# Reordering the six branch-output products of a two-layer trunk, with new homes for the first experts' weights

## Chip, cores and metric

One core of one Trainium2 chip. The metric is the device time of one launch in microseconds (us), lower is better. Engines: PE is TensorE, DVE is VectorE, ACT is ScalarE, SP is SyncE, which here does nothing but issue transfers.

## What is computed

Two identical layers over 256 tokens of width 1024, float32. The part of the reference that matters here:

```python
ret = retention(rq, rk, rv, rg)                    # 256 x 2048
att = dsa_attention(aq, ak, av, iq, ik, iw)        # 256 x 1024
merged = sigmoid(gr) * (ret @ w_ret_o) + sigmoid(ga) * (att @ w_dsa_o)
mix = merged @ w_out
h = layer_norm(alpha * x + mix)
x = layer_norm(alpha * h + hierarchical_moe(h))    # 32 experts, w_gate, w_up, w_down each
```

In each layer the mixer reads one input projection, `w_ret_o`, `w_dsa_o` and `w_out`; then all 32 experts' weights are streamed (6.3 MB for one expert) and applied to the tokens routed to them.

## The kernel before

**The stream of mixer tiles.** Weights of the mixer come as 28 tiles, nearly all of 2 MB (128 partitions x 4096 floats). Their order is `STREAM`: 20 input tiles, then `OUT_TILES` = dsa0, dsa1, ret00, ret01, ret10, ret11, out0, out1, numbers 20 to 27. `ret01` is the upper half of the inner dimension for output columns 0 to 511, `ret10` the lower half for columns 512 to 1023. SP loads tile i when the PE begins tile i-2 (`tile_used`). Every tile is split into a high and a low part, each of reduced precision: ACT copies the high part (`split_high`, L1321), DVE subtracts to get the low part (`split_low`, L1818), and the PE adds three products (high x high, low x high, high x low) for each product wanted. The output tiles 20 to 25 are computed transposed by `turned` (L734), the last of them by `turned_by_halves` (L742, products at L754), which does the first half of the inner dimension for all four blocks and then the second, so that half of the weights' place comes free in the middle of the tile.

**Places.** `ring` has six slots of 2 MB: raw tiles and their low parts in slots 0 to 2, high parts in slots 3 and 4, and slot 5 for `x_low` and `att_low`. A slot is two units of 1 MB, so ring units are numbered 0 to 11; unit 10 is `x_low`, unit 11 `att_low`. `ret_high` lies in `qk`, `ret_low` in `rg`, `att_high` in `aqT`; the retention gates and then the sum lie in `h` (`grT`), the attention gates in the first half of `rv` (`gaT`). The merged sum's high part is written over `att_high`, its low part over `x_high`.

**The first four experts.** Their weights are 24 units of 1 MB, loaded while the mixer still runs. `EARLY` lists (unit, home, tile): the unit is issued right behind that tile's load. `FIRST` lists (unit, home, what frees it) and is worked through in order by SP after the last tile, out1. SP waits for one entry's semaphore before it looks at the next. The semaphores: `ret11` fires in the middle of tile 25; `mid` at the first product with `w_out`, tile 26 (L793); `out00`, `out10`, `out01`, `out11` at four later products of `out_and_logits` (L821), of which `out01` is the first product of the router's logits (L813); `x1` and `x0` in the gathering of rows after that. Then SP loads experts 4 to 7, 2 MB at a time, as the first four release places, and so on in groups of four.

**The work after each product.** For dsa0 and dsa1 DVE multiplies the attention gates by the product (L2163), for each retention half it multiplies the retention gates (`gated`, L1801). `merge(n)` (L1807) adds the two for half n of the channels, ACT copies the high part (L1392), `merged_rest` (L1814) makes the low part and lets the PE go on. `fold_norm` and `centre_router` prepare the router's weights in between; PE's product for them stands at the start of ret00. PSUM is handed out in four groups in the order of `JOBS`; a job waits until the one four places earlier is free.

Of the kernel before, what the change touches and what calls it, by code (L numbers as in the profile page):

```python
# [15 lines left out]
P = 128  # L16
SEQ, D = 256, 1024
# [9 lines left out]
KC = D // P  # L27
# [30 lines left out]
IN_TILES += [(f"rv{i}", COL["rv"] + i * NB, NB) for i in range(1, 4)]  # L58
IN_TILES += [(f"{n}{i}", COL[n] + i * NB, NB) for n in ("rg", "gr", "ga")
             for i in range(SIZES[n] // NB)]  # L60
OUT_TILES = ["dsa0", "dsa1", "ret00", "ret01", "ret10", "ret11", "out0", "out1"]
WIDTH = [w for _, _, w in IN_TILES] + [NB] * len(OUT_TILES)
STREAM = {n: i for i, n in enumerate([n for n, _, _ in IN_TILES] + OUT_TILES)}
LAST = len(STREAM) - 1
# [6 lines left out]

EARLY = [(10, "spare0", "rg0"), (11, "spare1", "rg0"), (23, "table", "gr0"), (16, "rv1", "dsa0"),
         (2, 10, "ret00"), (1, "stage", "ret01"), (3, 11, "ret10"), (18, "rg0", "out1"),
         (22, "qk0", "out1")]
FIRST = [(6, 2, "ret11"), (0, "qk1", "mid"), (7, 3, ""), (19, "rg1", ""), (17, "rv0", "rv"),
         (8, 4, "out00"), (12, 6, ""), (4, 0, "out10"), (14, 8, ""), (9, 5, "out01"),
         (13, 7, ""), (5, 1, "out11"), (15, 9, ""), (20, "x1", "x1"), (21, "x0", "x0")]
GATE_PART = {2: (0, 0), 3: (0, 1), 0: (2, 0), 1: (2, 1), 4: (4, 0), 5: (4, 1), 6: (6, 0), 7: (6, 1)}  # L80
GATE_UNIT = {part: u for u, part in GATE_PART.items()}
FIRST_HOME = {u: home for u, home, _ in EARLY + FIRST}
# [9 lines left out]

JOBS = """XT0a XT1a Prv0a Pkav Pkbv Prq0v TIa TKa Paq0v IX0v IX1v Prq1v Taq0a Paq1v IX2v IX3v Prk0v
Taq1a Prk1v Prv1a RS0v Prv2a AS0v RS1v Prv3a AT0a AS1v Prg0a AO0a AT1a AS2v Prg1a AO1a AT2a AS3v
Prg2a AO2a AT3a RY0v Prg3a AO3a RY1v Pgr0a RT0a RY2v Pgr1a RT1a RY3v Pga0a RT2a Pga1a RT3a DO0v DO1v
RO0xv RO0yv RO1xv RO1yv OUT0v OUT1v HT0a RLv""".split()
JOB = {j[:-1]: n for n, j in enumerate(JOBS)}
READER = {j[:-1]: j[-1] for j in JOBS}
GROUPS = 4
# [3 lines left out]
RW = 8 + NE  # L103
# [60 lines left out]
def build(nc, x_in, w_in, w_ret_o, w_dsa_o, w_out, ln1_g, ln1_b, w_gate, w_up, w_down, ln2_g,  # L164
# [6 lines left out]
    with ctx:  # L171
# [3 lines left out]
        def sem(name):  # L175
            return ctx.enter_context(nc.semaphore(name))
# [65 lines left out]
        ret_high = split("ret_high", qk, 0, [P, 4 * RH, SEQ])  # L242
        ret_low = split("ret_low", rg, 0, [P, 4 * RH, SEQ])

        merged_high, merged_low = att_high, x_high


        rg_flat = rg[:, :, :, :].rearrange("p a t n -> p (a t n)")
# [91 lines left out]
        params_full_v, params_full_a = sem("params_full_v"), sem("params_full_a")  # L340
        params_copied = sem("params_copied")
        outside_in = {name: sem(f"{name}_in") for name in OUTSIDE}
        mid_free, rv_free = sem("mid_free"), sem("rv_free")
        ret_used = sem("ret_used")
        out_used = {(half, n): sem(f"out_used{half}{n}") for half in range(2) for n in range(2)}
        x0_free, x1_free = sem("x0_free"), sem("x1_free")
        att_ready, ret_ready = sem("att_ready"), sem("ret_ready")
# [84 lines left out]
        def _(sp):  # L432
# [58 lines left out]
            for l in range(DEPTH):  # L491
                for name, i in STREAM.items():
# [37 lines left out]
                    for u, home, at_tile in EARLY:  # L530
                        if at_tile == name:
                            if home == "table":
                                sp.wait_ge(table_free, 1).then_inc(table_free, -1)
                            if home == "stage":
                                sp.wait_ge(stage_free, 1).then_inc(stage_free, -1)
                            load_first(l * NE, u)

                frees = dict(ret11=ret_used, mid=mid_free, rv=rv_free, x0=x0_free, x1=x1_free,
                             out00=out_used[0, 0], out10=out_used[0, 1],
                             out01=out_used[1, 0], out11=out_used[1, 1])  # L540
                for u, home, free in FIRST:
# [51 lines left out]
        def _(pe):  # L593
# [127 lines left out]
            def turned(tile, outs, xs, start=True, stop=True, done={}, first={}):  # L721

                i = STREAM[tile]
                wh, wl = parts(i)
                for b, out in enumerate(outs):
                    if b in first:
                        pe.wait_ge(first[b], 1).then_inc(first[b], -1)
                    for k in range(KC):
                        if b == 0:
                            arrived_low(i, k)  # L730
                        xh, xl = (v[:, k, :] for v in xs)
                        c = slice(b * P, (b + 1) * P)
                        for m, (a, v) in enumerate(((wh, xh), (wl, xh), (wh, xl))):
                            mm = nc.tensor.matmul(out, a[:, k, c], v,  # L734
                                                  start=(start and k == 0 and m == 0),
                                                  stop=(stop and k == KC - 1 and m == 2))
                            if b == 0 and k == 0:
                                give_back(i, mm, m)
                    if b in done:
                        finish(done[b], mm)  # L740

            def turned_by_halves(tile, outs, xs, done):  # L742

                i = STREAM[tile]
                wh, wl = parts(i)
                for half in range(2):
                    for b, out in enumerate(outs):
                        for k in range(half * KC // 2, (half + 1) * KC // 2):
                            if b == 0:
                                arrived_low(i, k)  # L750
                            xh, xl = (v[:, k, :] for v in xs)
                            c = slice(b * P, (b + 1) * P)
                            for m, (a, v) in enumerate(((wh, xh), (wl, xh), (wh, xl))):
                                mm = nc.tensor.matmul(out, a[:, k, c], v, start=False,  # L754
                                                      stop=(k == KC - 1 and m == 2))
                                if b == 0 and k == 0:
                                    give_back(i, mm, m)
                                if b == 0 and k == KC // 2 and m < 2:
                                    mm.then_inc(ret_used if m else high_used, 1)
                        if half == 1 and b in done:  # L760
                            finish(done[b], mm)

            def four(name):
                v = begin(name).rearrange("p b c -> p (b c)")
                return [v[:, b * SEQ:(b + 1) * SEQ] for b in range(4)]
# [1 line left out]
            def project_turned(tile):  # L767
                turned(tile, four("P" + tile), (x_high, x_low), done={3: "P" + tile})

            def outputs(n):  # L770

                x, y = begin(f"RO{n}x"), begin(f"RO{n}y")
                outs = [x[:, 0, 0:SEQ], x[:, 1, 0:SEQ], y[:, 0, 0:SEQ], y[:, 1, 0:SEQ]]
                if n == 0:
                    pe.wait_ge(columns_ready, 1).then_inc(columns_ready, -1)
                    nc.tensor.matmul(y[:, 1, 0:2 * RW], table("ones"), column_sums,
                                     start=True, stop=True).then_inc(columns_full, 1)
                turned(f"ret{n}0", outs, [v[:, 0:KC, :] for v in (ret_high, ret_low)], stop=False,
                       first={3: gw_ready} if n == 0 else {})
                upper = [v[:, KC:, :] for v in (ret_high, ret_low)]  # L780
                done = {1: f"RO{n}x", 3: f"RO{n}y"}
                if n == 0:
                    turned(f"ret{n}1", outs, upper, start=False, done=done)
                else:
                    turned_by_halves(f"ret{n}1", outs, upper, done)

            def out_block(out, t, n, terms, columns=slice(0, NB), began=None):

# [431 lines left out]
            for l in range(DEPTH):  # L1220
# [47 lines left out]
                project_turned("ga1")  # L1268
                turn_retention(3)
                for n in range(2):  # L1270
                    turned(f"dsa{n}", four(f"DO{n}"), (att_high, att_low), done={3: f"DO{n}"})
                copied("RT3", "RO0x")
                for n in range(2):
                    outputs(n)
                count_and_gather(out_and_logits())
                experts(first=True, tiles=first_quad, landed=first_in)
                pe.wait_ge(npass_pe, 1).then_inc(npass_pe, -1)
# [299 lines left out]
        def _(dve):  # L1577
# [220 lines left out]
            def gated(name, c):  # L1798

                ps = take(name)  # L1800
                step(V.tensor_tensor(grT[:, c:c + 2, :], grT[:, c:c + 2, :], ps[:, :, 0:SEQ],  # L1801
                                     ALU.mult))

            def merge(n):

# [114 lines left out]

            def centre_router():

                ps = banks("RO0y")[:, 1, 0:2 * RW]
                dve.wait_ge(columns_full, 1).then_inc(columns_full, -1)
                dve.wait_ge(rb_in, 16).then_inc(rb_in, -16)
                V.tensor_tensor(added, ps[:, RW:], rb[:, :], ALU.add)
                V.scalar_tensor_tensor(out=gw, in0=ps[:, 0:RW].unsqueeze(1).broadcast_to((P, KC, RW)),
                                       scalar=-1.0 / D, in1=gw, op0=ALU.mult, op1=ALU.add
                                       ).then_inc(gw_ready, 1)
# [155 lines left out]
            for l in range(DEPTH):  # L2085
# [71 lines left out]
                retained_low(3)  # L2157
                split_low(21)
                dve.wait_ge(gates_in, 4).then_inc(gates_in, -4)
                for n in range(2):  # L2160
                    ps = take(f"DO{n}").rearrange("p b (a s) -> p (b a) s", s=SEQ)
                    c = slice(4 * n, 4 * n + 4)
                    step(V.tensor_tensor(gaT[:, c, :], gaT[:, c, :], ps, ALU.mult))  # L2163
                    free(f"DO{n}")
                    split_low(22 + n)
                    if n == 0:
                        fold_norm()
                centre_router()
                split_low(24)
                gated("RO0x", 0)  # L2170
                free("RO0x")
                gated("RO0y", 2)
                free("RO0y")
                merge(0)
                split_low(25)
                merged_rest(0)
                split_low(LAST - 1)
                split_low(LAST, (0,))
                gated("RO1x", 4)
                free("RO1x")  # L2180
                gated("RO1y", 6)
                free("RO1y")
                merge(1)
                dve.sem_inc(rv_free, 1)
                split_low(LAST, (1,))
                merged_rest(1)

# [76 lines left out]
```

## Time and profile before

| | |
|---|---|
| median of 3 runs (lowest to highest) | 1599.76 us (1599.19 to 1600.12) |
| span of the profiled execution | 1597.9 us |
| median less that span | 1.9 us |
| PE busy | 1302.9 us, 82% |
| DVE busy | 619.6 us, 39% |
| ACT busy | 394.1 us, 25% |
| transfers | 524.60 MB, mean 328 GB/s |
| layer 1's stretches start after layer 0's by | 792.87 us |

Only one profiled execution is shown. The median stands 1.9 us above its span, which holds the first to the last instruction. The chain of waits that the profile follows back from the end is two pieces long and tells nothing here; what bounds each stretch is read from the windows and the order of issue instead. "Issue" rows of SP are the moments at which a transfer was given to the queue, not those at which it landed.

### The profile page before, as it was taken

The numbers are of one execution on the slowest core, as the hardware profiler recorded it, in microseconds if no ns is written. First come the engines' busy times: TensorE is split into PE (matmuls) and PEld (weight loads), VectorE is DVE, ScalarE is ACT, GpSimd is POOL, SyncE is SP. The second block draws the span as 40 slices with busy tenths as digits, with TensorE's granted clock in tenths as the row PEclk, the third lists the DMA queues.
The fourth block names the chain that finished last, engine by engine and source line by source line (L and its number), as shares of the span: only waits on it lengthen the run. The fifth ranks groups of instructions, "written<-read, shape, count | busy, mean of one in ns | idle before, by whom it ended". The sixth has DMA issues, their size and how long they took to land. (4 is left out here: it accounts for less than half of the span.)

```text
span 1597.9 us, 21422 instructions
## 1 busy us (share of the span) xinstructions
PE 1302.9 (82%) x8690; PEld 882.5 (55%) x8690; DVE 619.6 (39%) x1065; ACT 394.1 (25%) x458; POOL 0.2 (0%) x4
## 2 busy tenths in 40 slices
PE   9999999999756656657799999999997556556667
PEld 8998889995312212212298988899943122212212
DVE  6788676655100100100287876865541001000102
ACT  3334734333100000001143357343320000000011
POOL 0000000000000000000000000000000000000000
PEclk9999999999978877878899999999999778788779
DMA  8455446689999999999964454366999999999996
GB/s 305 166 194 190 163 159 216 246 351 424 426 429 427 428 428 427 428 427 428 404 223 164 159 211 170 121 247 233 397 427 426 427 424 428 425 429 427 429 425 276
DMA packets 98903, 524.60 MB, mean 328 GB/s; under 512 B 5504, under 2 KB 9984, under 8 KB 71184
## 3 DMA queue, kind: packets, MB, share of 16 engines
q1 hardware_dynamic: 98080, 523.10, 81.3%
q8 instruction: 51, 0.84, 0.2%
q10 hardware_dynamic: 752, 0.50, 0.1%
q14 instruction: 20, 0.16, 0.0%
HBM read 522.53 MB, written 1.05 MB: 328 GB/s over the span
## 5 line engine op out<-in xcount | busy, mean ns | idle before, releaser
L1057 PE MATMUL psum<-ring,aqT 128*32 128x512 f32 x1440 | 261.9, 707 | 114.0 <-PEq L1045 114.0
L1823 DVE TENSOR_TENSOR w_low<-ring,w_high 128x2048 fp32r<-128x2048 f32 (+2 forms) x108 | 239.8, 2260 | 70.8 <-DVEq L1822 69.4
L1331 ACT ACTIVATE w_high<-ring 128x2048 fp32r<-128x2048 f32 (+2 forms) x108 | 198.7, 1887 | 194.8 <-ACTq L1327 178.4
L1057 PE MATMUL psum<-spare,aqT 128*32 128x512 f32 x256 | 131.0, 701 | 96.3 <-PEq L1158 96.3
L2059 DVE TENSOR_TENSOR qk<-psum,qk 128x512 f32<-128x512 f32 x16 | 11.1, 692 | 481.6 <-DVEq L2058 481.6
L1057 PEld LDWEIGHTS psum<-ring,aqT 128*32 128x32 f32 x1440 | 66.9, 128 | 213.2 <-issue 213.2
L1057 PE MATMUL psum<-rv,tmp 128*32 128x512 f32 x240 | 123.1, 703 | 69.8 <-PEq L1185 69.8
L734 PE MATMUL psum<-x_high,w_high 128*128 128x256 f32 x512 | 146.8, 287 | 0.0
L734 PE MATMUL psum<-x_high,w_low 128*128 128x256 f32 x512 | 143.3, 280 | 0.0
L734 PE MATMUL psum<-x_low,w_high 128*128 128x256 f32 x512 | 143.2, 280 | 0.0
L637 PE MATMUL psum<-w_high,x_high 128*128 128x512 f32 (+2 forms) x352 | 138.7, 394 | 0.0
L637 PE MATMUL psum<-w_high,x_low 128*128 128x512 f32 (+2 forms) x352 | 136.3, 387 | 0.0
L637 PE MATMUL psum<-w_low,x_high 128*128 128x512 f32 (+2 forms) x352 | 135.7, 385 | 0.0
L1057 PEld LDWEIGHTS psum<-spare,aqT 128*32 128x32 f32 x256 | 29.4, 126 | 185.5 <-issue 185.5
L1057 PE MATMUL psum<-rg,tmp 128*32 128x512 f32 x240 | 123.3, 704 | 0.0
L1057 PE MATMUL psum<-x_xT,tmp 128*32 128x512 f32 x240 | 123.3, 704 | 0.0
L1057 PE MATMUL psum<-ring,tmp 128*32 128x512 f32 x208 | 116.0, 721 | 0.0
L1057 PEld LDWEIGHTS psum<-rv,tmp 128*32 128x32 f32 x240 | 27.7, 127 | 146.9 <-issue 146.9
L734 PEld LDWEIGHTS psum<-x_high,w_high 128*128 128x128 f32 x512 | 96.3, 188 | 2.8 <-issue 2.8
L734 PEld LDWEIGHTS psum<-x_high,w_low 128*128 128x128 f32 x512 | 96.9, 189 | 1.4 <-issue 1.4
L734 PEld LDWEIGHTS psum<-x_low,w_high 128*128 128x128 f32 x512 | 96.0, 187 | 0.0
L2072 DVE TENSOR_TENSOR qk<-qk,psum 128x512 f32<-128x512 f32 x16 | 17.2, 1077 | 184.8 <-DVEq L2070 184.8
(285 smaller groups left out, 2301.4 us busy)
## 6 DMA issues: line engine op xcount, KB each, us to landing
ring<-in_w_gate_dram SPq DMA_DIRECT2D x56, 2048.0 KB, 33.0
ring<-in_w_in_dram SPq DMA_DIRECT2D x34, 2048.0 KB, 7.9
ring<-in_w_up_dram SPq DMA_DIRECT2D x28, 2048.0 KB, 21.8
spare<-in_w_up_dram SPq DMA_DIRECT2D x14, 2048.0 KB, 14.3
rv<-in_w_down_dram SPq DMA_DIRECT2D x12, 2048.0 KB, 31.1
rg<-in_w_down_dram SPq DMA_DIRECT2D x12, 2048.0 KB, 35.5
x_xT<-in_w_down_dram SPq DMA_DIRECT2D x12, 2048.0 KB, 39.9
ring<-in_w_down_dram SPq DMA_DIRECT2D x12, 2048.0 KB, 29.0
```

The costliest lines, as they stand in the source:

```text
L637: mm = nc.tensor.matmul(ps[:, t, 0:w], a, b[:, k, :], start=(k == 0 and m == 0), stop=(k == KC - 1 and m == 2))
L734: mm = nc.tensor.matmul(out, a[:, k, c], v, start=(start and k == 0 and m == 0), stop=(stop and k == KC - 1 and m == 2))
L1057: mm = nc.tensor.matmul(bank[s, :], lhs[:, c, s], w[:, k, n * NB:(n + 1) * NB], start=(c == 0), stop=(c == chunks - 1))
L1331: nc.scalar.activation(half_tile(high, i % HIGH, w, b), half_tile(ring, i % RAW, w, b), ACT.Copy).then_inc(high_ready, 1)
L1823: V.tensor_tensor(half_tile(low, i % RAW, w, b), half_tile(ring, i % RAW, w, b), half_tile(high, i % HIGH, w, b).bitcast(f32), ALU.subtrac ...
L2059: loop_step(V.tensor_tensor(msig, bank_g, msig, ALU.mult))
L2072: V.tensor_tensor(hid.rearrange("p (j q) -> p j q", j=FC), msig.rearrange("p (q j) -> p j q", j=FC), bank_u.rearrange("p (q j) -> p j q", ...
```

## The change

The four retention tiles come first, then the two attention tiles. So ret00 to ret11 are tiles 20 to 23, dsa0 and dsa1 tiles 24 and 25, and dsa1 is now the one computed by halves. The router's small product moves from the start of ret00 to the start of ret10 (the same place in the tile count). The merged sum's high part no longer goes over `att_high` but over the attention gates in `rv`. The homes of all 24 units stay the same; when they are issued changes:

```diff
-OUT_TILES = ["dsa0", "dsa1", "ret00", "ret01", "ret10", "ret11", "out0", "out1"]
+OUT_TILES = ["ret00", "ret01", "ret10", "ret11", "dsa0", "dsa1", "out0", "out1"]
...
-EARLY = [(10, "spare0", "rg0"), (11, "spare1", "rg0"), (23, "table", "gr0"), (16, "rv1", "dsa0"),
-         (2, 10, "ret00"), (1, "stage", "ret01"), (3, 11, "ret10"), (18, "rg0", "out1"),
-         (22, "qk0", "out1")]
-FIRST = [(6, 2, "ret11"), (0, "qk1", "mid"), (7, 3, ""), (19, "rg1", ""), (17, "rv0", "rv"),
-         (8, 4, "out00"), (12, 6, ""), (4, 0, "out10"), (14, 8, ""), (9, 5, "out01"),
-         (13, 7, ""), (5, 1, "out11"), (15, 9, ""), (20, "x1", "x1"), (21, "x0", "x0")]
+EARLY = [(10, "spare0", "rg0"), (11, "spare1", "rg0"), (23, "table", "gr0"), (16, "rv1", "ret00"),
+         (2, 10, "ret10"), (1, "stage", "ret11"), (18, "rg0", "dsa1"), (22, "qk0", "dsa1"),
+         (0, "qk1", "out0"), (19, "rg1", "out0")]
+FIRST = [(6, 2, "dsa1"), (3, 11, "mid"), (7, 3, ""), (8, 4, "out00"), (12, 6, ""),
+         (4, 0, "out10"), (14, 8, ""), (9, 5, "out01"), (13, 7, ""), (5, 1, "out11"),
+         (15, 9, ""), (17, "rv0", ""), (20, "x1", "x1"), (21, "x0", "x0")]
...
-RO0xv RO0yv RO1xv RO1yv OUT0v OUT1v HT0a RLv
+RO0xv RO0yv RO1xv RO1yv DO0v DO1v OUT0v OUT1v HT0a RLv     (DO0, DO1 were ahead of RO0x)
...
-        merged_high, merged_low = att_high, x_high
+        merged_high, merged_low = split("merged_high", rv, 0, [P, KC, SEQ]), x_high
```

On DVE the end of the mixer now reads:

```diff
+                fold_norm()
+                split_low(22)
+                gated("RO0x", 0)
+                gated("RO0y", 2)
+                split_low(23)
                 centre_router()
                 split_low(24)
-                gated("RO0x", 0)
-                free("RO0x")
-                gated("RO0y", 2)
-                free("RO0y")
+                gated("RO1x", 4)
+                gated("RO1y", 6)
+                split_low(25)
+                gated_attention(slice(0, 4), take("DO0"))
+                free("DO0")
                 merge(0)
-                split_low(25)
                 merged_rest(0)
                 split_low(LAST - 1)
                 split_low(LAST, (0,))
-                gated("RO1x", 4)
-                free("RO1x")
-                gated("RO1y", 6)
-                free("RO1y")
+                for b in range(2):
+                    gated_attention(slice(4 + 2 * b, 6 + 2 * b), take("DO1")[:, b:b + 1, :])
+                free("DO1")
                 merge(1)
-                dve.sem_inc(rv_free, 1)
                 split_low(LAST, (1,))
                 merged_rest(1)
```

and on the PE:

```diff
-                    turned(f"dsa{n}", four(f"DO{n}"), (att_high, att_low), done={3: f"DO{n}"})
-                copied("RT3", "RO0x")
+                    retained_outputs(n)       # waits for RT3's copy between ret00 and ret01
                 for n in range(2):
-                    outputs(n)
+                    attended_outputs(n)       # dsa0 whole, dsa1 by halves
```

ACT's order is unchanged: it splits tiles up to 25, waits for merge(0) and copies its high part, then splits tiles 26 and 27.

## Rows read from the trace of the kernel before

**Rows 1.** The page: GB/s in 40 equal slices of the span.

```profile
GB/s 305 166 194 190 163 159 216 246 351 424 426 429 427 428 428 427 428 427 428 404 223 164 159 211 170 121 247 233 397 427 426 427 424 428 425 429 427 429 425 276
```

**Rows 2.** Windows: busy time of each engine, PE clock, DMA share, GB/s.

```profile
303.20:325.60 22.40, 22.40 (x194) 22.40 (x193) 12.63 (x8) 8.38 (x5) 0.00 (x0) 1.00 0.53 189
...
440.00:760.00 320.00, 195.52 (x1314) 72.97 (x1306) 21.52 (x55) 24.64 (x49) 0.00 (x0) 0.80 1.01 428
```

**Rows 3.** Timeline of SP's issues in layer 0: start, duration, what.

```profile
303.22 0.37 SPq L524 DMA_DIRECT2D ring<-in_w_ret_o_dram  x1
314.42 11.57 SPq L524 DMA_DIRECT2D ring<-in_w_out_dram  x2
...
331.36 0.38 SPq L451 DMA_DIRECT2D ring<-in_w_gate_dram  x1
336.95 0.38 SPq L451 DMA_DIRECT2D qk<-in_w_gate_dram  x1
...
342.54 0.80 SPq L453 DMA_DIRECT2D ring<-in_w_up_dram  x2
348.17 0.38 SPq L451 DMA_DIRECT2D ring<-in_w_gate_dram  x1
...
357.48 0.80 SPq L453 DMA_DIRECT2D ring<-in_w_up_dram  x2
...
362.51 0.38 SPq L451 DMA_DIRECT2D ring<-in_w_gate_dram  x1
...
365.03 4.54 SPq L453 DMA_DIRECT2D x_xT<-in_w_down_dram  x2
371.87 10.15 SPq L461 DMA_DIRECT2D ring<-in_w_gate_dram  x4
```

**Rows 4.** Windows of transfers issued into an empty queue.

```profile
303.22:307.72 4.50, 4.50 (x41) 4.50 (x40) 2.29 (x2) 3.72 (x2) 0.00 (x0) 1.00 0.73 237
314.42:318.92 4.50, 4.50 (x41) 4.50 (x40) 4.09 (x4) 4.35 (x3) 0.00 (x0) 1.00 0.72 252
...
303.00:304.00 1.00, 1.00 (x11) 1.00 (x10) 0.00 (x0) 0.63 (x1) 0.00 (x0) 1.00 0.00 0
...
317.00:318.00 1.00, 1.00 (x11) 1.00 (x10) 1.00 (x1) 1.00 (x1) 0.00 (x0) 1.00 1.05 408
```

**Rows 5.** Windows up to and after the release out01, both layers.

```profile
325.62:357.48 31.86, 31.86 (x204) 28.35 (x202) 17.43 (x23) 10.04 (x8) 0.00 (x0) 1.00 0.98 390
357.48:377.35 19.87, 19.75 (x177) 14.81 (x180) 12.03 (x58) 10.68 (x16) 0.00 (x0) 1.00 1.03 423
...
1118.00:1150.35 32.35, 32.35 (x208) 28.84 (x206) 17.42 (x23) 10.04 (x8) 0.00 (x0) 1.00 0.96 385
```

**Rows 6.** Transfer issued at 369.25: KB, us from issue to landing.

```profile
x_xT<-in_w_down_dram SPq DMA_DIRECT2D x1, 1024.0 KB, 8.1
```

**Rows 7.** Timeline of DVE, ACT and PE at the mixer's end.

```profile
315.20 1.23 DVE L1807 TENSOR_TENSOR h<-h,rv 128x1024 f32<-128x1024 f32 x1
...
327.83 4.50 DVE L1823 TENSOR_TENSOR w_low<-ring,w_high 128x2048 fp32r<-128x2048 f32 x2 [5.52 <-DVEq L1822]
335.66 2.29 DVE L1823 TENSOR_TENSOR w_low<-ring,w_high 128x2048 fp32r<-128x2048 f32 x1 [3.33 <-DVEq L1822]
...
343.42 1.22 DVE L1814 TENSOR_TENSOR x_high<-h,att_high 128x1024 fp32r<-128x1024 f32 x1
...
318.19 1.04 ACT L1392 ACTIVATE att_high<-h 128x1024 fp32r<-128x1024 f32 x1
325.77 3.72 ACT L1331 ACTIVATE w_high<-ring 128x2048 fp32r<-128x2048 f32 x2 [6.54 <-ACTq L1327]
333.60 1.92 ACT L1331 ACTIVATE w_high<-ring 128x2048 fp32r<-128x2048 f32 x1 [4.11 <-ACTq L1330]
...
336.45 0.39 PE L793 MATMUL psum<-w_high,att_high 128*128 128x512 f32 x1
...
347.68 0.40 PE L793 MATMUL psum<-w_high,att_high 128*128 128x512 f32 x1
```

More of the change, by code:

```diff
@@ L94 @@
 Taq1a Prk1v Prv1a RS0v Prv2a AS0v RS1v Prv3a AT0a AS1v Prg0a AO0a AT1a AS2v Prg1a AO1a AT2a AS3v
-Prg2a AO2a AT3a RY0v Prg3a AO3a RY1v Pgr0a RT0a RY2v Pgr1a RT1a RY3v Pga0a RT2a Pga1a RT3a DO0v DO1v
-RO0xv RO0yv RO1xv RO1yv OUT0v OUT1v HT0a RLv""".split()
+Prg2a AO2a AT3a RY0v Prg3a AO3a RY1v Pgr0a RT0a RY2v Pgr1a RT1a RY3v Pga0a RT2a Pga1a RT3a RO0xv RO0yv
+RO1xv RO1yv DO0v DO1v OUT0v OUT1v HT0a RLv""".split()
 JOB = {j[:-1]: n for n, j in enumerate(JOBS)}
@@ L342, in build @@
         outside_in = {name: sem(f"{name}_in") for name in OUTSIDE}
-        mid_free, rv_free = sem("mid_free"), sem("rv_free")
-        ret_used = sem("ret_used")
+        mid_free = sem("mid_free")
+        dsa_used = sem("dsa_used")
         out_used = {(half, n): sem(f"out_used{half}{n}") for half in range(2) for n in range(2)}
@@ L536, in _ @@
                             load_first(l * NE, u)
-                frees = dict(ret11=ret_used, mid=mid_free, rv=rv_free, x0=x0_free, x1=x1_free,
+                frees = dict(dsa1=dsa_used, mid=mid_free, x0=x0_free, x1=x1_free,
                              out00=out_used[0, 0], out10=out_used[0, 1],
@@ L753, in turned_by_halves @@
                             for m, (a, v) in enumerate(((wh, xh), (wl, xh), (wh, xl))):
-                                mm = nc.tensor.matmul(out, a[:, k, c], v, start=False,
-                                                      stop=(k == KC - 1 and m == 2))
+                                mm = nc.tensor.matmul(out, a[:, k, c], v,
+                                                      start=(b % 2 == 0 and k == 0 and m == 0),
+                                                      stop=(k == KC - 1 and m == 2),
+                                                      skip_group_check=True)
                                 if b == 0 and k == 0:
@@ L758, in turned_by_halves @@
                                 if b == 0 and k == KC // 2 and m < 2:
-                                    mm.then_inc(ret_used if m else high_used, 1)
+                                    mm.then_inc(dsa_used if m else high_used, 1)
                         if half == 1 and b in done:
@@ L768, in project_turned, with retained_outputs @@
                 turned(tile, four("P" + tile), (x_high, x_low), done={3: "P" + tile})
-            def outputs(n):
+            def retained_outputs(n):
                 x, y = begin(f"RO{n}x"), begin(f"RO{n}y")
                 outs = [x[:, 0, 0:SEQ], x[:, 1, 0:SEQ], y[:, 0, 0:SEQ], y[:, 1, 0:SEQ]]
-                if n == 0:
+                if n == 1:
                     pe.wait_ge(columns_ready, 1).then_inc(columns_ready, -1)
@@ L778, in outputs, with attended_outputs @@
                 turned(f"ret{n}0", outs, [v[:, 0:KC, :] for v in (ret_high, ret_low)], stop=False,
-                       first={3: gw_ready} if n == 0 else {})
-                upper = [v[:, KC:, :] for v in (ret_high, ret_low)]
-                done = {1: f"RO{n}x", 3: f"RO{n}y"}
+                       first={3: gw_ready} if n == 1 else {})
                 if n == 0:
-                    turned(f"ret{n}1", outs, upper, start=False, done=done)
-                else:
-                    turned_by_halves(f"ret{n}1", outs, upper, done)
+                    copied("RT3", "RO0x")
+                turned(f"ret{n}1", outs, [v[:, KC:, :] for v in (ret_high, ret_low)], start=False,
+                       done={1: f"RO{n}x", 3: f"RO{n}y"})
+            def attended_outputs(n):
+                outs = four(f"DO{n}")
+                if n == 0:
+                    turned("dsa0", outs, (att_high, att_low), done={3: "DO0"})
+                    return
+                turned_by_halves("dsa1", outs, (att_high, att_low), {1: "DO1", 3: "DO1"})
             def out_block(out, t, n, terms, columns=slice(0, NB), began=None):
@@ L1802, in gated, with gated_attention @@
                                      ALU.mult))
+                free(name)
+            def gated_attention(c, ps):
+                ps = ps.rearrange("p b (a s) -> p (b a) s", s=SEQ)
+                step(V.tensor_tensor(gaT[:, c, :], gaT[:, c, :], ps, ALU.mult))
             def merge(n):
@@ L1921, in centre_router @@
             def centre_router():
-                ps = banks("RO0y")[:, 1, 0:2 * RW]
+                ps = banks("RO1y")[:, 1, 0:2 * RW]
                 dve.wait_ge(columns_full, 1).then_inc(columns_full, -1)
@@ L2159, in _ @@
                 dve.wait_ge(gates_in, 4).then_inc(gates_in, -4)
[L2160 to L2167, printed above, removed]
+                fold_norm()
[3 more added lines that the diff above has]
+                split_low(23)
                 centre_router()
                 split_low(24)
-                gated("RO0x", 0)
-                free("RO0x")
-                gated("RO0y", 2)
-                free("RO0y")
+                gated("RO1x", 4)
[3 more added lines that the diff above has]
+                free("DO0")
                 merge(0)
-                split_low(25)
                 merged_rest(0)
```

## The prediction

> **What bounds the kernel now.** I read the page's row of GB/s first [rows 1]. It shows two layers, each with a stretch at 120 to 250 GB/s (the mixer) and one that stands at 424 to 429 GB/s to the layer's end (the experts). A window inside the second says that nothing but the transfers is full there: 428 GB/s and a DMA share of 1.01, with PE busy 195.5 of 320 us [rows 2]. So an experts' stretch ends when its last byte comes, and a layer's time is the moment at which the stream of transfers becomes unbroken, plus the bytes left by then, over the rate. In the mixer it is the other way round: from 303.2 to 325.6 PE is busy for all of 22.40 us while the queue moves 189 GB/s [rows 2]. The mixer's end is PE's, and idle time of the queue in it is only worth something if bytes of the experts are put there.
>
> The seam is at out1, the last mixer tile, issued at about 325.62 (the second of the pair that starts at 314.42 and lasts to 325.99) [rows 3]. From there until 357.48 the queue moves 390 GB/s with its start-up included, and 423 GB/s after it [rows 5]: from out1 on the stream is unbroken. It is fed by SP's list, whose releases are moments of PE's work: 331.36, 336.95 (mid), 342.54 (out00), 348.17 (out10), 357.48 (out01), 362.51 (out11), 365.03 (x1) and, by the landing row, 369.25 (x0) [rows 3, 6].
>
> **Part 1, units moved ahead of out1.** A unit is 1024 KB, 1.049 MB. Before, seven units go out ahead of out1, and 18 and 22 behind it. Afterwards 18 and 22 go behind dsa1 (the load at 303.22), 0 and 19 behind out0 (314.42), and 3 leaves the early list for `mid`: ten units ahead of out1, net three more. Room: 22.40 us at 189 GB/s are the 4.2 MB of two tiles [rows 2]; four units add 4.2 MB. At 408 GB/s [rows 4] all 8.4 MB take 20.6 us and about 1.8 us to start, against 22.4 us from 303.22 to 325.62. It just fits, and out1 can't flow before about 1.8 us after its issue anyway, so I cost it at nothing. If the queue were never short afterwards, each layer would gain 3 x 1.049 / 0.423 = 7.4 us, 14.9 us in all.
>
> **Part 2, what SP's list can feed.** Now SP has only fourteen units behind out1 instead of seventeen, and the releases stay where PE puts them. I follow the new list. dsa1's release at 331.4 gives 1 unit, mid at 336.95 two, out00 two, out10 two. Two units take 5.0 us at 0.42, and the releases are 5.6 us and more apart, so the queue runs dry before each, and it is quite empty when out01 comes at 357.48. All the lead of part 1 is spent waiting by then. What decides is the work that stands behind out01: 9, 13, 5, 15, 17, 20, 21, seven units. Before it was six, for 17 went out ahead of it.
>
> Before, backlog at 357.48: issued from out1 on are 2 + 11 units, 13.63 MB; moved are 31.86 x 0.390 = 12.43 MB [rows 5]; left 1.20 MB. With the six units 7.50 MB must pass, without a break: 7.50 / 0.423 = 17.7 us after 357.48. Layer 1: 13.63 less 32.35 x 0.385 = 12.45, left 1.18 MB.
> After: backlog nothing, a restart, and seven units: 7.34 / 0.423 = 17.4 us plus the restart. Difference per layer: restart less (1.20 - 1.05) / 0.423 = 0.36 us, or 0.30 us in layer 1.
>
> **The price of a restart.** Two tiles issued into an empty queue moved 237 and 252 GB/s in the first 4.50 us after their issue, against 408 GB/s when it runs full [rows 4]: 1.067 and 1.134 MB, worth 2.61 and 2.78 us, so 1.9 and 1.7 us are lost. I take 1.75. Bounds: not below 0.8 us, since nothing at all moves from the issue at 303.22 to 304.00 [rows 3, 4]; not above 2.6 us, a loss of 1.9 us with a slower first unit, for which I allow 0.7.
> The Trainium skill ("DMA: Bandwidth & Descriptors", section on latency and other measured facts) gives about 600 ns to the first byte of a transfer issued by SP. By that alone each restart would cost 0.6 us, 0.3 us a layer net and 0.5 us in all. The trace does not agree: it lost 1.7 and 1.9 us.
>
> Sum: (1.75 - 0.36) + (1.75 - 0.30) = 2.8 us. The later releases don't take it back: 362.51 + 1.75 + five units at 2.48 gives 376.7, the same as 357.48 + 1.75 + seven (376.6); x1 and x0 have only two and one unit behind them and end at 371.7 and 373.5. The next issue, 371.87, comes ahead of 376.6 too [rows 3], and from there the queue was full to the layer's end [rows 1, 2].
>
> **Part 3, PE.** The number and size of products is the same, and PE was busy throughout [rows 2, 5], so only a new wait could move it. At its start ret00 needs only heads 0 and 1, copied long before; the wait for RT3's copy now stands 11 us later, behind ret00. The router's product keeps its place in the third of the six tiles. Each PSUM job still takes a group whose reader ended at least a tile earlier. Free.
>
> **Part 4, ACT and DVE at the end.** The number of DVE operations hardly changes, one of 1.22 us becoming two of half its size. But merge(0) moves: it was at 315.20 [rows 7] and now needs dsa0's product, which PE ends at about 325.3 (two tiles of 11.2 us before out0's products at 336.45). Product with the gates 325.5 to 326.7, merge 326.9 to 328.1, ACT's copy 328.3 to 329.3 (1.04 each [rows 7]). Behind that copy on ACT is queued tile 26's split: 325.77 before, 329.4 now, so its halves are ready at 331.2 and 333.1. DVE: merged_rest to 330.8, low parts to 333.8 and 336.0. PE wants the first half at 336.45 [rows 7]: 2.6 us to spare. Tile 27's first low part ends at about 338.2 rather than 337.95 and is wanted only after two blocks of 2.8 us, at 342. The second merged half ends at about 344.9 rather than 344.64 and PE wants it at 347.68: 2.8 us to spare [rows 7]. Cost nothing, because PE's own products cover it; without the cover 3.6 us a layer.
>
> **The sum.** 1597.9 + 2.8 = 1600.7 us of span, and 1.9 us around it: 1602.5 us. That is 0.17% above the median. About 0.2%, 3.2 us, is what a measurement of this kernel can tell from no change.
>
> **Rivals.**
> *A, the lead is kept: faster.* The releases would have to feed the queue, which asks for PE's release out01 to come earlier, or for uneven engines to hide the restart. The first has no support in PE's rows. For the second: the unit issued at 369.25 landed at 377.35 [rows 6], the bytes say 357.48 + 17.7 = 375.2, so landings lag the mean engine by 2.1 us. If the pause lets the 16 engines level out, a layer gains 2.1 - 1.4 = 0.7 us: 1602.5 - 2.8 - 1.4 = 1598.3. With full keeping of the lead it is 1599.76 - 14.9 = 1584.9; that decides only from an out01 that is over 1.4 us earlier. Chance 0.13, most of it at the small end.
> *B, restart nearly free.* The transfer is issued ahead of the moment the queue runs dry, or loses 0.8 us only: +0.45 us a layer, 1600.7. Chance 0.17.
> *C, PE waits for a late split: slower.* If ACT's copy of merge(0) and the split of tile 26 take over 2.6 us longer than I lay out, PE stops at 336.45, and every later release, out01 too, comes that much later. A late landing of out0 or out1 by the two units put ahead of each would do the same. At 1.5 us a layer: 1602.5 + 3 = 1605.5. Against it: each of the durations is a row. Chance 0.12.
> *Forecast*, a net loss of 1.0 to 2.2 us a layer: 1601.8 to 1604.2. Chance 0.58.
>
> **Numbers.** Slower by over 0.2% needs more than 1.6 us a layer: a third of my main case (0.2) and nearly all of C, 0.32. Faster by over 0.2% is the larger end of A, 0.09. The rest, 0.59, is within 0.2%. The range must take in B and the small end of A, and the near part of C: 1598.0 to 1605.5.
>
> **What the profile after should show.** GB/s near 375 from 303.2 to 325.6. Dips in the windows between 331 and 357, above all no transfers for some 2 us or more ahead of 357.5, and the seven units behind it landing at about 377 to 379. PE without a gap up to 357, the release out01 at 357.4 to 357.6. ACT's copy of the first merged half at 328, tile 26's split behind it. If out01 moves, or the queue is not empty at 357.48, the sum is wrong; if PE has a gap at 336.45 or 347.68, part 4 is.

## The result, and the profile after

The changed kernel takes 1604.04 us (median of 7 runs, 1603.17 to 1605.75), the kernel before 1599.70 us (7 runs beside it, 1598.85 to 1601.10). The ratio is 1.0028, 95% interval 1.0018 to 1.0038: slower by 4.3 us. The forecast was 1602.5 us, within a range of 1598.0 to 1605.5. Its direction held, and so did the price that it put on the seam (the handover from the mixer's loads to the experts'); the whole was 1.5 us short, and that made the difference between "within 0.2%", which I held likelier, and "slower" (the interval reaches to both sides of 0.2%). The span of the profiled execution went from 1597.9 to 1602.3 us, by 4.4 us.

The page of the changed kernel, with the span and GB/s in 40 equal slices (to be laid beside [rows 1]):

```profile
span 1602.3 us, 21422 instructions
...
GB/s 304 171 195 190 155 158 216 284 309 425 426 425 427 428 429 427 428 427 427 404 219 161 159 210 176 116 257 298 309 429 426 420 427 427 428 427 427 428 426 274
```

The slice ahead of the unbroken stretch of the experts fell: the ninth from 351 to 309 GB/s, and in layer 1 the twenty-ninth from 397 to 309; the slice ahead of each rose, 246 to 284 and 233 to 298. Bytes went out earlier, and then the queue stood still.

Windows of the changed kernel (busy time of each engine, clock, DMA share, GB/s). First the stretch ahead of out1, then from each release to the next, then the last moments ahead of mid, out00 and out10, then what lies around out01, in both layers:

```profile
303.20:325.60 22.40, 22.40 (x194) 22.40 (x193) 10.59 (x7) 7.24 (x4) 0.00 (x0) 1.00 0.96 367
...
331.00:336.80 5.80, 5.80 (x50) 5.71 (x49) 5.64 (x3) 3.65 (x2) 0.00 (x0) 1.00 0.80 274
336.80:342.40 5.60, 5.60 (x26) 4.51 (x25) 5.06 (x5) 2.98 (x2) 0.00 (x0) 1.00 0.82 279
342.40:348.00 5.60, 5.60 (x38) 5.06 (x37) 2.02 (x2) 0.00 (x0) 0.00 (x0) 1.00 1.01 383
348.00:357.30 9.30, 9.30 (x48) 7.51 (x46) 4.68 (x15) 1.41 (x3) 0.00 (x0) 1.00 0.73 279
...
336.40:337.40 1.00, 1.00 (x6) 0.82 (x5) 1.00 (x1) 0.36 (x1) 0.00 (x0) 1.00 0.00 0
341.40:342.40 1.00, 1.00 (x6) 0.80 (x5) 1.00 (x1) 0.57 (x1) 0.00 (x0) 1.00 1.04 418
347.40:348.40 1.00, 1.00 (x7) 0.87 (x6) 0.00 (x0) 0.00 (x0) 0.00 (x0) 1.00 0.93 393
...
355.00:357.30 2.30, 2.30 (x16) 1.82 (x14) 1.78 (x11) 1.41 (x3) 0.00 (x0) 1.00 0.01 4
357.30:361.80 4.50, 4.50 (x41) 4.50 (x41) 3.16 (x16) 2.21 (x2) 0.00 (x0) 1.00 0.77 257
...
1150.60:1152.60 2.00, 2.00 (x14) 1.52 (x11) 1.56 (x9) 1.41 (x3) 0.00 (x0) 1.00 0.01 4
1152.60:1157.10 4.50, 4.50 (x41) 4.50 (x41) 3.16 (x16) 2.21 (x2) 0.00 (x0) 1.00 0.75 259
```

The lead is there: 367 GB/s ahead of out1 in place of 189 [rows 2]. It is gone by out01: in the last 2 us before it the queue moves 4 GB/s, in both layers, where the kernel before had moved 390 in the whole stretch up to there [rows 5]. The queue had run dry ahead of mid too (0 GB/s in 336.40 to 337.40), but not ahead of out00 and out10, where it still moved 418 and 393 GB/s. PE is busy for the whole of every window, so it did not wait in them.

SP's issues at out01 and out11 in the changed kernel (start, duration), and the transfer issued last, to home x0 (us from issue to landing, layer 0, then layer 1):

```profile
357.32 0.81 SPq L453 DMA_DIRECT2D ring<-in_w_up_dram  x2
...
362.35 0.38 SPq L451 DMA_DIRECT2D ring<-in_w_gate_dram  x1
```

```profile
x_xT<-in_w_down_dram SPq DMA_DIRECT2D x1, 1024.0 KB, 9.9
x_xT<-in_w_down_dram SPq DMA_DIRECT2D x1, 1024.0 KB, 11.1
```

The releases are where they were, 0.16 us early: 357.32 against 357.48, 362.35 against 362.51 [rows 3]. The unit to x0 needs 9.9 and 11.1 us where it needed 8.1 [rows 6]. It was issued at 369.08, so it landed at 379.0 instead of 377.35.

DVE, ACT and PE at the mixer's end of the changed kernel (beside [rows 7]):

```profile
325.29 1.22 DVE L1815 TENSOR_TENSOR rv<-rv,psum 128x1024 f32<-128x1024 f32 x1 [4.54 <-DVEq L1608]
326.65 1.23 DVE L1820 TENSOR_TENSOR h<-h,rv 128x1024 f32<-128x1024 f32 x1
329.26 1.23 DVE L1827 TENSOR_TENSOR x_high<-h,merged_high 128x1024 fp32r<-128x1024 f32 x1 [1.38 <-DVEq L1826]
331.07 6.88 DVE L1836 TENSOR_TENSOR w_low<-ring,w_high 128x2048 fp32r<-128x2048 f32 x3 [0.58 <-DVEq L1835]
...
343.20 1.22 DVE L1827 TENSOR_TENSOR x_high<-h,merged_high 128x1024 fp32r<-128x1024 f32 x1
```

```profile
328.06 1.06 ACT L1399 ACTIVATE merged_high<-h 128x1024 fp32r<-128x1024 f32 x1 [10.13 <-ACTq L1397]
329.02 3.70 ACT L1338 ACTIVATE w_high<-ring 128x2048 fp32r<-128x2048 f32 x2
```

```profile
336.28 0.39 PE L801 MATMUL psum<-w_high,merged_high 128*128 128x512 f32 x1
...
347.51 0.40 PE L801 MATMUL psum<-w_high,merged_high 128*128 128x512 f32 x1
```

The copy of the first merged half is at 328.06, tile 26's split at 329.02 behind it (325.77 before), and PE begins the output product at 336.28 and its second half at 347.51, each 0.17 us earlier than before. The late split is hidden, as laid out.

### The profile page after: what moved, and what is told of

It reads as the page before. It is cut to its first block and busy times, and to the rows that moved or that the text cites. A ratio compares the mean times of both kernels' runs of the same rounds, so it can differ in the third digit from the quotient of the medians.

```text
span 1602.3 us, 21422 instructions
## 1 busy us (share of the span) xinstructions
PE 1310.9 (82%) x8690; PEld 883.7 (55%) x8690; DVE 619.8 (39%) x1067; ACT 394.1 (25%) x458; POOL 0.2 (0%) x4
## 3 DMA queue, kind: packets, MB, share of 16 engines
HBM read 522.53 MB, written 1.05 MB: 327 GB/s over the span
## 5 line engine op out<-in xcount | busy, mean ns | idle before, releaser
L1065 PE MATMUL psum<-ring,aqT 128*32 128x512 f32 x1440 | 269.1, 721 | 112.2 <-PEq L1053 112.2
L1065 PE MATMUL psum<-spare,aqT 128*32 128x512 f32 x256 | 136.3, 723 | 98.9 <-PEq L1166 98.9
L2072 DVE TENSOR_TENSOR qk<-psum,qk 128x512 f32<-128x512 f32 x16 | 11.1, 692 | 479.4 <-DVEq L2071 479.4
```

What stands on the lines that cost most here:

```text
L1065: mm = nc.tensor.matmul(bank[s, :], lhs[:, c, s], w[:, k, n * NB:(n + 1) * NB], start=(c == 0), stop=(c == chunks - 1))
L2072: loop_step(V.tensor_tensor(msig, bank_g, msig, ALU.mult))
```

## The experiments

Seven runs were made, of five new kernels and two once more; each is compared with the kernel before on the same chip. Theory 1 is the forecast's: what counts is the work that stands behind the release out01 and whether the queue is empty there. Rival 2: the new order of products, of the copies, or the merged half's place has a price of its own. Rival 3: the units ahead of out1 disturb the mixer.

**e1_late17: the old order, one unit late.** On the kernel before:

```diff
-FIRST = [(6, 2, "ret11"), (0, "qk1", "mid"), (7, 3, ""), (19, "rg1", ""), (17, "rv0", "rv"),
+FIRST = [(6, 2, "ret11"), (0, "qk1", "mid"), (7, 3, ""), (19, "rg1", ""),
...
-         (13, 7, ""), (5, 1, "out11"), (15, 9, ""), (20, "x1", "x1"), (21, "x0", "x0")]
+         (13, 7, ""), (5, 1, "out11"), (15, 9, ""), (17, "rv0", "rv"), (20, "x1", "x1"), ...
```

> The kernel before, with one entry of SP's list moved: unit 17 (home rv0) is issued behind 15, as in the changed kernel, and no longer ahead of out00. Everything else, the order of the products too, stays as before. Theory 1 (what decides is the work behind the release out01: seven units instead of six, begun from an all but empty queue): backlog at 357.5 falls from 1.20 to 0.15 MB, so the queue runs dry for about 1.5 us and the layer ends 1.4 to 2.1 us later, the pair 3 to 4.3 us: the whole of the change's loss, 1602.7 to 1604.0 us. Rival 2 (the new order of products, of ACT's copies or the merged half's new place costs): no change, within 1 us of before. Rival 3 (the units ahead of out1 disturb the mixer): no change either.

Measured: 1605.18 us against 1600.13, ratio 1.0030 (1.0021 to 1.0039), 4.8 us slower. Moving one entry of one list in the old kernel brings the whole loss. Rivals 2 and 3 aren't needed for it: no product, copy or place was touched, and nothing was added ahead of out1. In the first 4.5 us after its release out01 it moved 289 GB/s in both layers, 1.4 us of full rate lost, so the queue ran dry there as expected. The time came out 0.5 us above the range I gave.

**e2_less_early: two units back behind out1.** On the changed kernel:

```diff
-         (2, 10, "ret10"), (1, "stage", "ret11"), (18, "rg0", "dsa1"), (22, "qk0", "dsa1"),
+         (2, 10, "ret10"), (1, "stage", "ret11"), (18, "rg0", "out1"), (22, "qk0", "out1"),
```

> The changed kernel, with units 18 and 22 issued behind out1 again, as before the change, so that two units fewer (one more than in the kernel before) go out ahead of out1. Theory 1: the queue still runs dry before out01, the lead of these two was spent waiting; the time stays at that of the changed kernel, 1604.0 within 0.7 us, and the only change in the trace is less idle time between 331 and 357. Rival 2: the same time. Rival 3 (the early units are what costs): about half the loss or more comes back, 1602 or less. If the early units did save time, 2 x 2 x 2.5 = 10 us would be lost: 1614.

Measured: 1604.54 us, ratio 1.0024 (1.0015 to 1.0033), 3.8 us slower than before; the changed kernel's 1.0028 lies within that interval. Two units a layer, 5 us of transfer each time, can be taken from the early list and no loss shows. Its window ahead of out01, and the first 4.5 us after it (the release is at about 357.0 here):

```profile
355.00:357.30 2.30, 2.30 (x16) 1.82 (x14) 1.86 (x9) 1.74 (x3) 0.00 (x0) 1.00 0.05 21
357.30:361.80 4.50, 4.50 (x41) 4.50 (x41) 3.16 (x16) 2.20 (x2) 0.00 (x0) 1.00 0.84 289
```

It too arrives there all but empty. Rival 3 would have given about half of the loss back, a ratio of 1.0014, which lies just outside the interval.

**e3_late14: eight units behind out01.** On the changed kernel:

```diff
-         (4, 0, "out10"), (14, 8, ""), (9, 5, "out01"), (13, 7, ""), (5, 1, "out11"),
+         (4, 0, "out10"), (9, 5, "out01"), (13, 7, ""), (14, 8, ""), (5, 1, "out11"),
```

> The changed kernel, with unit 14 moved in SP's list from behind the release out10 to behind out01 (after 9 and 13): eight units stand behind out01. Theory 1: each layer ends one unit's time later, 2.4 to 2.5 us, 4.9 us for the pair: 1608.9 us. Rivals 2 and 3: the order within the list plays no part, within 1 us of the changed kernel's 1604.0.

Measured: 1608.04 us, ratio 1.0050 (1.0037 to 1.0064): 8.0 us above before, against 3.8 to 4.8 for seven units. The eighth costs 3.5 us for both layers by the ratios, where 4.9 was expected, and the intervals reach that. The windows bear the expectation out more closely: in the 23.7 us after out01's release it moved 392 and 393 GB/s in the two layers and the changed kernel 391 and 391 (rows in the next section), the same bytes with one unit more to move, which at 422 GB/s is 2.5 us a layer. The unit to x0 took 12.4 us to land in each layer, 4.3 more than before.

```profile
x_xT<-in_w_down_dram SPq DMA_DIRECT2D x1, 1024.0 KB, 12.4
```

**e4_halves and e7_halves_again: six units behind out01.** On the changed kernel, with `att_half` given by a product in the middle of dsa1:

```diff
-        merged_high, merged_low = split("merged_high", rv, 0, [P, KC, SEQ]), x_high
+        merged_high, merged_low = att_high, x_high
... (entries of FIRST, shortened:)
-(7, 3, ""), (8, 4, "out00")            (15, 9, ""), (17, "rv0", ""), (20, "x1", "x1")
+(7, 3, ""), (17, "rv0", "rv"), (8, 4, "out00")       (15, 9, ""), (20, "x1", "x1")
...
+                                if b == 0 and k == KC // 2 and m == 2:
+                                    mm.then_inc(att_half, 1)
...
-                merged_split_high(0)
                 split_high(LAST - 1)
+                act.wait_ge(att_half, 1).then_inc(att_half, -1)
+                merged_split_high(0)
...
-                merged_rest(0)
                 split_low(LAST - 1)
+                merged_rest(0)
...
                 merge(1)
+                dve.sem_inc(rv_free, 1)
```

> The changed kernel, with the merged sum's high part over att_high again, the first half written once dsa1's first half of the inner dimension is done (331.3); on ACT tile 26 is split ahead of that copy, on DVE likewise. The attention gates' place is then free after merge(1), and unit 17 is issued there, ahead of out00. Six units stand behind out01. Theory 1: out01 at 357.3, a restart of 1.75 to 2.1 us and six units (6.29 MB at 0.423, 14.9 us) give 373.9 to 374.3, against 375.2 before and 376.8 in the changed kernel: 0.9 to 1.3 us a layer better than before, 1597.1 to 1597.9 us. Rival 2: if the merged half's new place alone costs, the time returns to 1599.7; if the order of products costs, it stays at 1604. Rival 3: it stays at 1604.

Measured: 1600.68 us, ratio 1.0002 (0.9993 to 1.0011). The loss is gone, but the gain over the kernel before that I expected is not there. (This version changes several things at once, the place of the merged half, the order on ACT and DVE, and unit 17's turn; by itself it doesn't say which of them took the loss away.) Run again:

> The kernel of e4_halves once more, unaltered. Its first run had the last unit landing 0.6 us a layer sooner than before, which would be 1.2 us of time, but measured 0.02% slower (interval 0.07% faster to 0.11% slower). Theory 1: 1599.0, 1.2 us below before, and 5 us below the changed kernel. If it lies at before or above it again, something outside the seam takes the gain back.

Measured: 1600.76 us, ratio 1.0010 (1.0001 to 1.0019). The expected gain is refuted: this version is at best level with the kernel before. The unit to x0 did land sooner after its issue, 7.4 and 7.6 us in the first run and 7.2 and 7.3 in the second, against 8.1 [rows 6]. A first part of where that goes shows right behind it, in e7_halves_again:

```profile
371.00:376.00 5.00, 5.00 (x48) 2.04 (x44) 1.93 (x9) 3.16 (x8) 0.00 (x0) 1.00 0.99 382
```

In 371 to 376 it moves 382 GB/s (the first run 393) where the kernel before moved 428 and e5_order_only, below, 431: some 0.5 us lost. My reading is this. The 2 MB issued at 371.65, a moment that PE sets, could flow fully only from about 373.4 if they lost what the other restarts did, and by the bytes the six units were through at about 374, so some of the 16 engines may have been empty by then. The trace does not tell the engines apart, so this is argued and not shown. If it holds, the most that a shorter list behind out01 can give is small.

**e5_order_only: the new order with the old backlog.** The kernel of e4_halves with seven units ahead of out1, eleven from there to out01, six behind:

```diff
-         (2, 10, "ret10"), (1, "stage", "ret11"), (18, "rg0", "dsa1"), (22, "qk0", "dsa1"),
-         (0, "qk1", "out0"), (19, "rg1", "out0")]
+         (2, 10, "ret10"), (1, "stage", "ret11"), (0, "qk1", "out0"), (18, "rg0", "out1"),
+         (22, "qk0", "out1")]
...
(entries of FIRST, shortened:)
-(7, 3, ""), (17, "rv0", "rv"), (8, 4, "out00")
+(7, 3, ""), (19, "rg1", ""), (17, "rv0", "rv"), (8, 4, "out00")
```

> The new order of products (retention first, ACT's and DVE's order of e4_halves, the merged half over att_high), but SP's issues as in the kernel before in number: seven units ahead of out1 (10, 11, 23, 16, 2, 1, 0), eleven between out1 and out01 with 17 among them, six behind out01. Theory 1: the queue carries the same backlog of 1.2 MB at out01 and never runs dry; the unit issued last at 369.2 lands 8.1 us later, as before; the time is that of the kernel before, 1600.1 within 0.8 us. Rival 2 (the order of products has a price of its own, which e4_halves hid under its gain): 1601.5 or more, with the last unit landing after 8.1 us all the same.

Measured: 1600.01 us against 1599.46, ratio 0.9999 (0.9990 to 1.0008). Four retention tiles ahead of two attention tiles cost nothing that these runs can tell. Its queue does not stop at out01, and the unit to x0 lands 7.9 us after its issue:

```profile
355.00:357.30 2.30, 2.30 (x16) 1.82 (x14) 1.79 (x11) 1.34 (x3) 0.00 (x0) 1.00 1.02 408
357.30:361.80 4.50, 4.50 (x40) 4.50 (x40) 3.16 (x15) 2.21 (x2) 0.00 (x0) 1.00 1.04 425
```

**e6_changed_again: the changed kernel once more.**

> The changed kernel once more, unaltered, on the same chip as the others of this call. Theory 1: 1604.3, 0.27% above before; the last unit lands 9.9 to 11.1 us after its issue. It is the measure for the other two, and shows how far the experts' stretch, with a full queue in both executions, differs between two executions of one kernel.

Measured: 1603.47 us against 1599.46, ratio 1.0027 (1.0016 to 1.0038). The unit to x0 took 10.5 us in layer 0 and 9.5 in layer 1, the second below the range expected.

All of them by what stands behind out01, the ratio turned into us at 1600, and the time of x0's unit from issue to landing in layer 0 and 1:

| kernel | behind out01 | queue at out01 | landing, us | against before, us |
|---|---|---|---|---|
| before | 6 | full | 8.1, 8.1 | 0 |
| e5_order_only | 6 | full | 7.9, 7.9 | -0.2 |
| e4_halves | 6 | runs dry | 7.4, 7.6 | +0.3 |
| e7_halves_again | 6 | runs dry | 7.2, 7.3 | +1.6 |
| changed | 7 | empty | 9.9, 11.1 | +4.5 |
| e6_changed_again | 7 | empty | 10.5, 9.5 | +4.3 |
| e1_late17 | 7 | near its end | 10.9, 9.8 | +4.8 |
| e2_less_early | 7 | empty | 11.8, 9.5 | +3.8 |
| e3_late14 | 8 | empty | 12.4, 12.4 | +8.0 |

The 95% intervals of these times reach some 1.4 to 2.2 us to either side. So the order within a group of six or seven says nothing, and the ends of neighbouring groups touch (e7_halves_again and e2_less_early); the groups themselves are apart.

## Why the prediction held, and where it was short

**What bounds.** Held. The experts' stretch has the same rate before and after, and the moment at which the stream becomes unbroken moved.

**Part 1, the lead.** Held: three units more a layer went out ahead of out1 at no cost to PE (367 GB/s in 303.2 to 325.6; 375 was laid out), and they gave nothing. e2 took two of them away and lost nothing.

**Part 2, the list behind out01.** What decides held: one entry later in the old kernel gives the loss (e1), one more in the new one adds to it (e3), and two early units more or less change nothing that can be told (e2). The queue was empty at 357.3. One step on the way there did not hold. I had the queue run dry before each release, since two units take 5.0 us and the releases are 5.6 us apart. But a pair that itself starts from an empty queue takes 5.0 + 1.75 = 6.75 us, by my own price of a restart, so it outlasts the gap to the next release. The rows show it: dry ahead of mid, still at 418 and 393 GB/s ahead of out00 and out10, dry again from about 355. The forecast came to no harm by it only because the gap from out10 to out01 is 9.3 us.

**The price of a restart.** 1.75 us was put down. Measured in the changed kernel: 257 GB/s in the first 4.5 us is 1.16 MB, worth 2.73 us at 423, so 1.77 us were lost; layer 1 with 259 gives 1.74. That term was right. The 600 ns that the Trainium skill states ("DMA: Bandwidth & Descriptors", latency and other measured facts) are the time to the first byte, which is another thing, and 0.3 us short of this trace: here the first byte moved some 0.9 us after the issue at 357.32. Full rate came only some 3 us after the issue (352 GB/s in 359.40 to 360.40, 426 in the next 1 us), and the loss counts all of that.

**The seam as a whole.** The 23.7 us from each kernel's own release out01, the kernel before and then the changed one, layer 0 and layer 1:

```profile
357.48:381.18 23.70, 23.57 (x213) 15.98 (x216) 14.64 (x67) 11.66 (x18) 0.00 (x0) 1.00 1.02 422
1150.35:1174.05 23.70, 23.58 (x213) 15.99 (x216) 14.65 (x67) 11.68 (x18) 0.00 (x0) 1.00 1.02 422
```

```profile
357.32:381.02 23.70, 23.58 (x213) 15.98 (x216) 14.65 (x67) 11.66 (x18) 0.00 (x0) 1.00 0.97 391
1152.61:1176.31 23.70, 23.58 (x213) 15.98 (x216) 14.65 (x67) 11.66 (x18) 0.00 (x0) 1.00 0.97 391
```

31 GB/s less over 23.7 us are 0.73 MB, 1.74 us at 422. Less the 0.36 and 0.30 us that the changed kernel has fewer bytes to move, the seam costs 1.38 us in layer 0 and 1.44 in layer 1. The forecast's terms were 1.39 and 1.45: the seam came out as laid out, with all that follows the restart (out11's release, x1, x0 and the load at 371.7) in the window.

**What was mis-sized.** The forecast took these 2.8 us for the whole, by the step "from there the queue was full to the layer's end", and so put everything behind the seam at nothing. The span grew by 4.4 us: some 1.6 us come from outside the two seams. SP's issue at out01 in layer 1, the kernel before and then the changed one, says where:

```profile
1150.35 0.80 SPq L453 DMA_DIRECT2D ring<-in_w_up_dram  x2
```

```profile
1152.61 0.80 SPq L453 DMA_DIRECT2D ring<-in_w_up_dram  x2
```

The first out01 comes 0.16 us early, the second 2.26 us late. So 2.4 us are lost between them, where layer 0's seam accounts for 1.4, and 2.1 us behind the second, where layer 1's seam accounts for 1.4. These are differences of single executions, and such stretches scatter: in e6_changed_again, the same kernel with the same span, layer 1's out01 comes at 1153.54, 0.9 us later still. The excess is likely no accident of one trace, though. By the ratios of many runs the changed kernel, e6 and e1 lie 4.3 to 4.8 us above before, where 2.8 us (1.0018) is at or near the low end of each interval, and e1's seams too account for only 2.9 us of its 4.8 (396 and 397 GB/s in the same 23.7 us).

The cause of the 1.6 us is open. One candidate is the rate with a full queue. In 450 to 600 the traces have, in GB/s, 428 before and in e5_order_only, the two whose queue did not run short at out01; 427 and 425 in the two executions of the changed kernel, 424, 425 and 427 in e1, e2 and e3, 425 and 425 in e4 and e7. That looks like a link, and 3 GB/s over 150 us would be 1.05 us. The same stretch of layer 1 (1243 to 1393) does not bear it out: 426 before and 427 in e5, against 425, 426, 425, 427, 427, 428 and 427 in the seven others, in the same order. The rows of the kernel before and of e1_late17 in layer 0, then of the kernel before and of e4_halves in layer 1:

```profile
450.00:600.00 150.00, 88.62 (x606) 32.28 (x607) 10.46 (x28) 9.16 (x19) 0.00 (x0) 0.80 1.01 428
...
1243.00:1393.00 150.00, 88.62 (x596) 31.69 (x600) 10.45 (x28) 9.15 (x19) 0.00 (x0) 0.76 1.01 426
```

```profile
450.00:600.00 150.00, 87.10 (x572) 30.99 (x576) 10.46 (x28) 9.16 (x19) 0.00 (x0) 0.76 1.00 424
```

```profile
1243.00:1393.00 150.00, 89.87 (x600) 32.35 (x604) 10.57 (x28) 9.16 (x19) 0.00 (x0) 0.76 1.01 428
```

So that a shortage at out01 slows the stream 100 us later is not shown. The lower rates come from short moments and not from the whole stretch, and the kernel before has one too, in layer 1: 381 GB/s in 1299 to 1303, against 344 in 508 to 513 of e1_late17. What brings them on, no run here shows.

**Parts 3 and 4.** Held: every operation named came 0.2 to 0.5 us earlier than laid out (the second merged half was ready at 344.4 rather than 344.9). e5 shows that order and copies cost nothing that can be told (0.9990 to 1.0008). The new place of the merged half has a price only through what it forbids: it keeps rv0 taken until the last output product, and so puts unit 17 behind out01. e1, which moves unit 17 alone, brings a loss as large as the change's, and e4, which lets it go back, is rid of it.

**Rivals.** A, the lead is kept or the pause levels the engines: the opposite happened. B, a cheap restart: 1.77 us was measured. C, PE waits: it did not.

## What to carry to other kernels

Where a prefetch list is worked through in order and its releases come from compute, write for each release "its moment + restart, if the queue is dry by then, + all that still stands behind it"; the latest of these ends the stream, and bytes moved ahead of another release buy nothing. Whether the queue is dry at a release is to be counted with the restart of the load before it, which I left out. So before a buffer is laid on a place, ask when that place would otherwise have been given back, and to which side of the deciding release its load falls. A loss at such a seam is best read from the bytes moved in a window of one length behind the deciding release. The time that the last load takes from issue to landing tells the groups apart (7.2 to 8.1, 9.5 to 11.8, 12.4 us), but scatters by over 2 us within one.

## What the runs showed of the hardware

- A transfer issued into an empty queue lost 1.7 to 1.9 us of full rate, in four windows (237, 252, 257 and 259 GB/s in the first 4.5 us).
- Where the next load was issued only some 2 us before the queue's last bytes were through, the rate fell to 382 (e7) and 393 GB/s (e4) over 5 us, against 428 and 431 where the backlog was larger (before, e5). That the near meeting is what does it is argued.
- With the queue full, windows of 150 us moved 424 to 428 GB/s, with short dips (381 GB/s over 4 us in the kernel before, 344 over 5 us in e1). Their cause is open, and so is that of the 1.6 us by which the changed kernel lost more than its two seams.
